# Gated linear attention layer on 8 cores: decayed keys made by ScalarE exponentials and one VectorE product, and all v evictions moved to ScalarE

### Which function is being tuned?

```python
h = modulate(rmsnorm(x), shift, scale)
q, k, v, g, lf, lb, cb, cc, cx = split(h @ w_in)
for each direction (forward, backward), 4 heads, dk 128, dv 256:
    log_a = log_sigmoid(low @ w_gate + b_gate) / 16
    cum  = cumsum(log_a) inside a chunk;  last = cum at the chunk's end
    q_e, k_e = q * exp(cum), k * exp(-cum)
    o    = tril(q_e @ k_e^T) @ v + q_e @ S
    S    = exp(last) * S + (k * exp(last - cum))^T @ v     # k decayed to the chunk's end
mix = concat(rmsnorm(o_f + o_b) * silu(g), cb * conv(cc * cx)) @ w_out
x = x + gate1 * mix;  x = x + gate2 * swiglu(modulate(rmsnorm(x)));  out = rmsnorm(x)
```

### What was edited?

`kf` (the keys decayed to the tile's end) was `E2` times the decay `E1[last]` times k, four VectorE instructions, one per head. Now VectorE writes -last/16 of each head into four columns of `stat` behind the scan (`nl`), ScalarE overwrites the sums in `sp_u` with exp(sum/16 - last/16) in four instructions of 128 columns (`EF`), and VectorE multiplies by k in one instruction that reads `sp_u`. So ScalarE's next gate into the same `sp_u` buffer waits for that product, and no longer for `E2`. All v evictions are ScalarE's.

```diff
             def chain(t):
                 pe.wait_ge(A.sem, A.at("u", t, "b", "kdec"))
                 if t == NT - 1:
-                    pe.wait_ge(A.sem, A.at("v", 1, NT - 2))
-                    pe.wait_ge(V.sem, V.at("v", 1, NT - 1))
+                    pe.wait_ge(A.sem, A.at("v", 1, NT - 1))
...
# ScalarE, part "gate"
                     if i >= 2:
-                        act.wait_ge(A.sem, A.at("u", *UNITS[i - 2], "E2"))
+                        act.wait_ge(V.sem, V.at("u", *UNITS[i - 2], "kf"))
...
# ScalarE, part "sums"
                     act.activation(out=E2[i % 2][:], in_=cum[:], func=AF.Exp, scale=1.0 / 16).then_inc(A.sem, A.tick(*key, "E2"))
+                    act.wait_ge(V.sem, V.at(*key, "nl"))
+                    act.wait_ge(A.sem, A.n)
+                    for h in range(4):
+                        act.activation(out=heads(cum[:])[:, h, :], in_=heads(cum[:])[:, h, :], func=AF.Exp, scale=1.0 / 16,
+                                       bias=stat[:, 52 + 4 * (i % 2) + h:53 + 4 * (i % 2) + h]).then_inc(A.sem, A.tick(*key, "EF"))
...
# ScalarE, v groups
-                            elif t % 2 == 0:
+                            else:
                                 copy((kind, n, t), v_sb[:, t, n * 512:(n + 1) * 512], B.of(kind, n, t)[:])
...
# VectorE, part "scan"
+                    if i >= 2:
+                        dve.wait_ge(A.sem, A.at("u", *UNITS[i - 2], "EF"))
+                    dve.wait_ge(V.sem, V.n)
+                    dve.tensor_scalar(out=stat[:, 52 + 4 * (i % 2):56 + 4 * (i % 2)], in0=heads(sp_u[i % 2][:])[:, :, 127 if d == "f" else 0],
+                                      scalar1=-1.0 / 16, scalar2=None, op0=ALU.mult).then_inc(V.sem, V.tick(*key, "nl"))
...
# VectorE, part "sums"
-                    dve.wait_ge(V.sem, V.n)
-                    for h in range(4):
-                        dve.scalar_tensor_tensor(out=kf[i % 2][:, h, :], in0=E2[i % 2][:, h * 128:(h + 1) * 128], scalar=decs[:, i, h:h + 1],
-                                                 in1=tile_of(k_sb, t)[:, h, :], op0=ALU.mult, op1=ALU.mult).then_inc(V.sem, V.tick(*key, "kf"))
+                    dve.wait_ge(A.sem, A.at(*key, "EF"))
+                    dve.tensor_tensor(out=kf[i % 2][:], in0=tile_of(k_sb, t), in1=heads(sp_u[i % 2][:]), op=ALU.mult).then_inc(V.sem, V.tick(*key, "kf"))
...
# VectorE, v groups
-                            if kind == "v" and t % 2 == 1:
-                                copy((kind, n, t), v_sb[:, t, n * 512:(n + 1) * 512], B.of(kind, n, t)[:])
```

### Where does the old version spend its time?

How to read it: one execution, slowest core, us unless ns; L and a number is a source line. 1 busy time by engine, 2 the same in 40 slices (tenths; PEclk the granted TensorE clock), 3 DMA queues, 4 the chain that set the end, 5 groups by cost and what they waited for, 6 DMA issues and landing times.

```text
span 1744.4 us, 21395 instructions; the slowest of 8 cores (1738.2 to 1744.4 us)
## 1 busy us (share of the span) xinstructions
PE 1606.7 (92%) x8114; PEld 758.9 (44%) x8114; DVE 500.2 (29%) x853; ACT 352.8 (20%) x694; POOL 276.1 (16%) x251
## 2 busy tenths in 40 slices
PE   0447999998999999998999999999999999999996
PEld 0333444444445444444444444444444444444442
DVE  0331431188245532235110221110220011220047
ACT  1242551156332311124001000001001000000124
POOL 1000000000000001341000252000351000540046
PEclk9999999999999999999999999999999999999998
DMA  9999975776778678453697345534354341454423
GB/s 170 218 192 204 217 126 97 130 122 99 134 121 144 109 176 173 74 97 73 107 147 125 69 85 97 91 55 73 70 94 82 69 85 37 73 105 88 83 82 150
DMA packets 50999, 198.28 MB, mean 114 GB/s; under 512 B 3420, under 2 KB 3796, under 8 KB 47444
## 3 DMA queue, kind: packets, MB, share of 16 engines
q0 software_dynamic: 43568, 159.59, 53.7%
q1 hardware_dynamic: 7332, 37.33, 6.3%
HBM read 348.10 MB, written 8.39 MB: 204 GB/s over the span
## 4 chain that ended last, share of the span: by engine, by line
PE 86%; DMA 7%; DVE 4%; issue 2%; ACT 1%; SPq 0%; POOL 0%; DVEq 0%; POOLq 0%; ACTq 0%
PE psf L379 61%; PE psf L639 14%; PE psf L629 3%; DMA slab<-w_mod 2%; DMA glagb<-gla_norm_g 2%; DMA slab<-w_in 2%; PE psf L609 2%; PE psf L373 1%; PE psf L386 1%; PE psf L396 1%; DVE kf L1007 1%; DVE sp_u L992 0%; PE psf L393 0%; PE psf L412 0%; PE psf L439 0%
## 5 line engine op out<-in xcount | busy, mean ns | idle before, releaser
L379 PE MATMUL psf<-h2T,slab 128*128 128x512 bf16 x2688 | 582.0, 379 | 0.0
L379 PEld LDWEIGHTS psf<-h2T,slab 128*128 128x128 bf16 x2688 | 262.7, 98 | 319.2 <-issue 4.0
L1267 POOL TENSOR_TENSOR xres<-xres,etmp 128x512 f32<-128x512 f32 x160 | 211.8, 1328 | 242.8 <-DVE etmp L1107 242.8
L639 PE MATMUL psf<-slab,hT 128*128 128x512 bf16 x1152 | 249.1, 379 | 0.0
L379 PE MATMUL psf<-hxT,slab 128*128 128x512 bf16 x1024 | 225.2, 379 | 0.0
L879 ACT ACTIVATE sgate<-psf 128x512 bf16<-128x512 f32 x88 | 52.6, 598 | 779.9 <-PE psf L379 761.2
L1241 DVE TENSOR_TENSOR hT<-psf,sgate 128x512 bf16<-128x512 f32 x88 | 60.8, 691 | 481.3 <-PE psf L379 481.3
L1107 DVE TENSOR_TENSOR etmp<-psf,bc 128x512 f32<-128x512 f32 x160 | 110.0, 691 | 275.8 <-PE psf L639 174.0
L639 PEld LDWEIGHTS psf<-slab,hT 128*128 128x128 bf16 x1152 | 112.7, 98 | 135.9
L379 PEld LDWEIGHTS psf<-hxT,slab 128*128 128x128 bf16 x1024 | 99.3, 98 | 119.4 <-issue 4.3
L379 PE MATMUL psf<-slab,hxT 128*128 128x512 bf16 x512 | 118.4, 387 | 0.0
(11 more groups left out here) (187 smaller groups left out, 1000.6 us busy)
## 6 DMA issues: line engine op xcount, KB each, us to landing
slab<-w_mod POOLq DMA_DIRECT2D x24, 2048.0 KB, 17.7
slab<-w_ffn_gate POOLq DMA_DIRECT2D x11, 2048.0 KB, 15.1
slab<-w_ffn_up POOLq DMA_DIRECT2D x11, 2048.0 KB, 15.2
slab<-w_in POOLq DMA_DIRECT2D x9, 2048.0 KB, 27.6
slab<-w_ffn_down POOLq DMA_DIRECT2D x12, 1536.0 KB, 11.8
xt<-xs SPq DMA_DIRECT2D x16, 1024.0 KB, 11.9
slab<-w_conv POOLq DMA_DIRECT2D x8, 1536.0 KB, 20.8
xres<-xs SPq DMA_DIRECT2D x8, 1024.0 KB, 12.5
```

The lines of the kernel that those rows point to most:

```text
L379: ins = pe.matmul(ps, lhsT=lhs(k), rhs=rhs(k), start=(k == 0), stop=(k == KC - 1))
L639: ins = pe.matmul(ps[:], lhsT=hT[:, c, t * 128:(t + 1) * 128], rhs=slab[:, c, :], start=(c == 0), stop=(c == nk - 1))
L1267: pool.tensor_tensor(out=x, in0=x, in1=etmp[added[0] % 2][:], op=ALU.add).then_inc(G.sem, G.tick("res", added[0]))
```

### How fast was the old version?

| what | value |
|---|---|
| time, median of 3 runs | 1749.94 us (1748.99 to 1750.32) |
| the profiled execution | 1746.02 us, span of the slowest core 1744.4 us |
| TensorE / VectorE / ScalarE / GpSimd busy | 92% / 29% / 20% / 16% |
| first to last start of E1 (16 units) | 350.3 to 432.5 us |
| 390 to 415 us, busy | TensorE 23.25, VectorE 24.17, ScalarE 17.20 of 25 us |
| one ScalarE copy of 128x1024 (line 754) | 1049 ns |

### What did the forecast say?

TensorE sets the end; in the interleaved stage ScalarE would replace VectorE as setting the step. Some 13 longer steps add 7 us, the mod job returns 2, the last units a little: net about 5 us slower, 1755 us, range 1749.5 to 1760.

### Did it help?

New time over old: 1.0044, so close to no change.

The changed kernel takes 1756.6 us (median of 5 runs, 1755.44 to 1756.79) beside 1749.77 us for the kernel before on the same chip: 1.0044 times as long, 95% interval 1.0032 to 1.0056. The profiled execution, at 1756.62 us, has spans of 1749.2 to 1755.1 us; that of the kernel before, at 1746.02 us, is one of its faster ones.

The account below looks back on a forecast made before the run.

Parts of the forecast that it names:

- ScalarE's step: From E1 to E1 where the 16 units are interleaved with the v groups: about 5.6 us, longer than 5.03 us before.
- v copy and key copy: ScalarE's two copies in each step, priced at 1.23 us from the trace before; the v copy in every step.
- E1 and E2: ScalarE's two exponentials in each step, priced at 1.24 us from the trace before.
- EF with the wait ahead: Four new ScalarE instructions of 128 columns, 0.2 to 0.25 us each, with the wait ahead about 1.0 us.
- standing until kf is done: ScalarE stands still before the gate: 0.68 us of product and two handovers, about 0.85 us.
- gate and logarithm: ScalarE's last work in the step, priced at 1.32 us from the trace before.
- The sum over the stage: Some 13 longer steps cost 7 us, the mod job returns 2, the last two units a little: net about 5 us slower.
- The step before: ScalarE's step in the kernel before, from E1 to E1, taken as 5.03 us with idle time in it.
- The modulation job: The mod job between the v jobs would run in ScalarE's shadow and give 2 us back.
- The last two units: The last two units of the stage would be a little shorter; no size given.
- The way to the other side: EF overlaps well, kf wait hidden, ScalarE's step 4.5 us, kf waits vanish, time 1744 us; chance of faster 0.12.

### Why was the prediction right?

**The main cause.** The change lengthened ScalarE's loop until it set the pace: from one unit's E1 to the next one's, 5.60 us passed where 4.93 us had passed before. It put in four EF instructions (1.38 us from the end of E2 to the end of EF), a stand of 0.88 us until VectorE's product is done, because the next gate goes into the buffer that the product reads, and a v copy (0.48 us) in every step instead of every second, 2.5 us more in the mean. Without them 3.1 of the 5.60 us are left, so in a step of 4.93 us ScalarE had room for about 1.8 us (estimated from these numbers). With EF written to buffers of its own, so that the stand was gone, the step was 4.79 us and the kernel took 1748.67 us, not to be told from the kernel before (ratio 0.9994, interval 0.9983 to 1.0004), where the change had 1.0044. And the kernel before with nothing but that wait had a step of 5.37 us and took 1.0028 times as long (1.0016 to 1.004).

**The step was right, and its exactness is luck.** The prediction summed ScalarE's step (copies, exponentials, EF, standing for the product, gate) to about 5.6 us; it is 5.60, because errors cancel: EF was priced 0.38 us too low, the copies, E1, E2 and the gate together 0.45 us too high. The measured values are of one step of the changed kernel on core 1, with the times in its trace in brackets.

| term | predicted, us | measured, us |
|---|---|---|
| v copy and key copy | 1.23 | 0.95 (401.73 to 402.68) |
| E1 and E2 | 1.24 | 1.16 (397.08 to 398.24) |
| EF with the wait ahead | 1.0 | 1.38 (to 399.62) |
| standing until kf is done | 0.85 | 0.88 (to 400.50) |
| gate and logarithm | 1.32 | 1.23 (to 401.73) |

The copies and exponentials were priced from a stretch in which ScalarE had idle time between them; when it is full they start 0.5 us apart. The EF instructions were priced at 0.20 to 0.25 us each from copies of 512 and 1024 columns. They start 0.30 us apart, and the last takes 0.39 us. The Trainium skill, "ScalarE: Activation LUTs", section "What ACT_TABLE_LOAD costs", gives an activation whose bias is a column of SBUF about 280 ns plus 0.833 ns for each column, and an overlap of some 93 ns back to back. The traces agree: 128 columns take a median of 388 ns (the page's rule gives 387) and overlap by about 90 ns, and 512 columns with such a bias take 723 ns (707 by the rule).

**The sum over the stage was too low.** The prediction had +7 us for some 13 steps, 2 us back at the modulation job between the v jobs, and a little back in the last two units: +5 us. From the first to the fourteenth E1 passed 66.8 us before and 75.2 us after in the mean of the eight cores, so these 13 steps alone cost 8.3 us. Three terms were mis-sized.

- The step before. The prediction compared with 5.03 us, which is the longer of two steps in turn (4.83 and 5.03); the mean is 4.93 us. So an ordinary step grew by 0.67 us and not by 0.57.
- The modulation job. The two steps around it took 12.9 us before and 14.2 us after in the mean of the cores, 3.1 and 3.0 us more than two ordinary ones: almost nothing came back. Core 1 is an exception there (13.50 and 13.61 us, 1.2 us back). TensorE's wait for that job's `mrow` grew from 2.7 to 4.9 us on every core, so the job did not run in ScalarE's shadow.
- The last two units. The last step took 5.90 us on seven cores before, and 6.23 us on five cores after. On the eighth before it took 6.90 us, on the other three after 6.91 to 7.11 us; on these the granted clock fell inside it. Nothing was saved.

**Less than the stage lost reached the end.** By TensorE's key transposes the stage of the 16 units is 9.2 us longer in the mean of the cores. From the last of them to the end of the span the mean fell from 1307.3 to 1305.6 us, so 1.7 us came back behind the stage; that leaves 7.5 us. The medians (1756.6 and 1749.77 us) differ by 6.8 us, with up to 4.4 us between executions of the kernel before, so this is as near as the sum can be checked. That the forecast of 5 us came as near to 6.8 as it did is luck in part: the stage lost 9.2 us, and what was given back behind it the prediction did not have.

A part of the 1.7 us is a fall of TensorE's clock. On core 1 it lay just behind the stage before, where TensorE had no waits to hide it, and inside the last step after. The windows view (start:end, length, busy time of TensorE, its loads, VectorE, ScalarE and GpSimd, granted clock, DMA share, GB/s) of 437.0 to 445.7 us before and of 432.0 to 437.3 us after:

```profile
437.00:445.70 8.70, 8.70 (x36) 3.71 (x34) 1.92 (x5) 2.69 (x4) 0.00 (x0) 0.81 1.01 248
```

```profile
432.00:437.30 5.30, 5.30 (x23) 2.14 (x20) 3.27 (x6) 4.32 (x8) 0.00 (x0) 0.68 1.02 153
```

In each, single microseconds have 0.50, the lower of the two levels (1.2 GHz), and others 1.00. Ahead of the fall TensorE had waited 0.86 us for kf before, and 2.46 us for `mrow` after. The 32 matmuls behind the last key transpose took 8.70 us before and 7.07 us after on this core. But that is one core's picture. Before, these matmuls took 8.70 to 8.76 us on three cores and 7.07 us on five, and after 8.34 us on one and 7.07 us on seven, 0.5 us less in the mean. Why the fall comes there on some cores and not on others, and where the rest of the 1.7 us comes from, no run shows.

**The way to the other side did not come about** (EF overlapping well, the wait for kf hidden, a step of 4.5 us, 1744 us), and the reason is in one row: the wait for kf could not be hidden, since EF, the product and the next gate use one buffer one after the other. Where it was taken away, the step came to 4.79 us and not to the 4.5 us of that rival, because ScalarE is then busy without a gap: copies, E1 and E2, EF, gate and logarithm. So even without its wait the idea shows no gain in time (ratio 0.9994, 0.9983 to 1.0004): what VectorE is spared, ScalarE has to do.

**What the moved v evictions cost.** By themselves, in the kernel before, they cost nothing (ratio 0.9988, interval 0.9977 to 0.9999), since ScalarE had room. Little was gained, too: VectorE had held a v copy only in every second step; those steps fell from 4.83 to 4.63 us, and the others stayed at 5.03 us. Within the change they cost 0.5 us in every second step: with the odd tiles back on VectorE the step was 5.35 us instead of 5.60 us, and the kernel still took 1.0035 times as long as before (1.0022 to 1.0049). Whether that is faster than the change (1.0044) the intervals don't tell.

**No single term makes the loss.** With EF as one instruction of 512 columns (which leaves out three heads' own decay) the stand of 0.89 us stayed, and yet the kernel took 1748.55 us, ratio 0.9991 (0.998 to 1.0002), with a step of 5.03 us. Taking either 0.8 us of standing or 0.57 us of EF out of the loop was enough. So the loop's length is the cause; the wait is the part of it that bought nothing. EF's four instructions alone, with neither the wait nor the moved v copies, were not run.

### What carries over to other kernels?

When work moves from a full engine to one with room, add up the receiving engine's whole loop, with every stretch in which it stands for the other, and compare it with the step of today: here 20% of busy time over the whole kernel hid a stage in which 2.5 us more in a step (1.38 of EF, 0.88 of standing, 0.24 of v copy in the mean) didn't fit. Overwriting a buffer in place can tie a later writer to another engine's reader; look at who may write next, and give the result a buffer of its own if one is free. Price short instructions by one of their own width and kind, and not by dividing a wide one.

### What did the runs show of the hardware that was not expected?

Four ScalarE exponentials of 128 columns with a bias column took 1.29 us together (1.28 in most steps), while one of 512 columns took 0.72 us, 1.8 times as long for the same elements. A handover between ScalarE and VectorE, from the end of one instruction to the start of the one that waited, took 0.10 us from EF to kf (399.62 to 399.72) and 0.09 us from kf to the gate (400.41 to 400.50). And the same 32 matmuls took 8.70 us at a granted clock of 0.81 and 7.07 us at 1.00, on different cores of one execution of the same kernel: a comparison of one core in two traces can be off by 1.6 us in such a stretch, so compare all the cores.
